# A hybrid decoder layer on one core: adaLN scale first, logits between chunks, sample-state products between z chunks, state stores split

## The edit

The adaLN blocks come in the order scale, scale, shift, shift, with a second row buffer (in `vT`, not yet in use there), so that two blocks' rows are made before their columns. The norm's scale is applied to `hT` when the two scale blocks are there; the shift is added tile by tile, each with a signal to TensorE. The three logit products run between the products of the first three q/k chunks, and the gates of the tokens are worked out after the sixteenth short convolution. Constants that are needed later are loaded after block 5. The z chunks become ordinary chunks ahead of the delta rule, and the 64 sample products alternate with their products, into a bank of their own; VectorE does 56 taps there, and 16 instead of 20 in each level. `UNITS` is laid out anew, with the state updates and the gates earlier. The first half of the new states is stored ahead of the first of the eight late adaLN blocks, the second half ahead of the fourth, and slots are assigned to match.

```diff
-BLOCKS = ([("ada", BW * n) for n in range(4)]
+FIRST = (2, 3, 0, 1)
+BLOCKS = ([("ada", BW * n) for n in FIRST]
...
-         + [(j - B_ADA + 2) % RING for j in range(B_ADA, NB)])
+         + [2, 0, 1, 2, 3, 0, 1, 2, 3, 0, 1, 2])
...
 UNITS = {
-    (0, "gram"): [("z", 0), ("z", 1)],
-    (0, 0, "z"): [("dec", 0), ("z", 2)], (0, 0, "m"): [("z", 3)],
-    (0, 1, "z"): [("sk", 0)], (0, 1, "m"): [("z", 4)],
...
-    (1, 3, "z"): [("ou", 11), ("gc", 6)], (1, 3, "m"): [("ou", 12), ("gc", 7)],
-    (1, 4, "z"): [("ou", 13), ("ou", 14)], (1, 4, "m"): [("ou", 15), ("ln", 0)],
-    (1, 5, "z"): [("rows", 4)], (1, 5, "m"): [("cols", 4), ("ln", 1), ("rows", 5), ("ogs", 0)],
...
+    (0, "gram"): [("gd", 0), ("gd", 1)],
+    (0, 0, "z"): [("tr", 0), ("gd", 2)], (0, 0, "m"): [("gd", 3)],
+    (0, 1, "z"): [("ou", 0), ("gd", 4)], (0, 1, "m"): [("ou", 1)],
...
+    (1, 1, "z"): [("ou", 12), ("gc", 7)], (1, 1, "m"): [("ou", 13), ("rows", 4)],
+    (1, 2, "z"): [("ou", 14), ("cols", 4)], (1, 2, "m"): [("rows", 5)],
+    (1, 3, "z"): [("ou", 15), ("cols", 5)], (1, 3, "m"): [("rows", 6)],
+    (1, 4, "z"): [("cols", 6)], (1, 4, "m"): [("rows", 7), ("ln", 0)],
+    (1, 5, "z"): [("cols", 7), ("rows", 8)], (1, 5, "m"): [("ln", 1), ("cols", 8), ("ogs", 0), ("rows", 9)],
...
 # SyncE
-                if j == B_ADA:
-                    for i in range(2):
-                        sp.wait_ge(*taken(("ou", 8 * i + 7)))
-                        sp.dma_start(O["s_sample"][:, 4096 * i:4096 * (i + 1)], ...
+                if j in (B_ADA, B_ADA + 3):
+                    i = 0 if j == B_ADA else 1
+                    sp.wait_ge(*taken(("ou", 8 * i + 7)))
+                    sp.dma_start(O["s_sample"][:, 4096 * i:4096 * (i + 1)], ...
...
 # TensorE, chunk(n)
+                t = n - C_QK
                 for k in range(KD):
+                    if t == 0:
+                        pe.wait_ge(h_ready, k + 1)
                     mm = pe.matmul(ps[:, n % 2, 0:NT], ring[:, PLACE[j], k, (n % CPB) * P:(n % CPB + 1) * P],
                                    hT[:, k, :], start=(k == 0), stop=(k == KD - 1))
+                    if t < 3:
+                        t0, m = TILES[t]
+                        ba_mm = pe.matmul(ps[0:m, 3, 2 * H * t:2 * H * (t + 1)], hT[:, k, t0:t0 + m], wba[:, k, :],
+                                          start=(k == 0), stop=(k == KD - 1))
...
+                    if n >= C_Z:
+                        x = n - C_Z
+                        sk_mm = pe.matmul(ps[:, 6, 2 * (H * x + k):2 * (H * x + k) + 2], Sd[x // 4][:, H * (x % 4) + k, :],
+                                          kq[:, k, x, :], start=True, stop=True)
...
-            for a in range(4):
-                rows(a)
...
-                    columns(a - 1)
+            rows(0)
+            rows(1)
+            pe.wait_ge(in_cv, 16)
+            columns(0)
+            columns(1)
...
+            rows(2)
+            rows(3)
+            columns(2)
             columns(3)
-            pe.wait_ge(h_ready, 1)
-            for t, (t0, m) in enumerate(((0, P), (P, P), (NPR, NDE))):
-                for k in range(KD):
-                    mm = pe.matmul(ps[0:m, 3, 2 * H * t:2 * H * (t + 1)], hT[:, k, t0:t0 + m], wba[:, k, :],
-                                   start=(k == 0), stop=(k == KD - 1))
...
-            for n in range(C_V, C_END):
+            for n in range(C_V, C_Z):
+                chunk(n)
+            pe.wait_ge(dec_in, 1)
...
+            for n in range(C_Z, C_END):
                 chunk(n)
...
+                if c == 0:
+                    pe.wait_ge(sk_taken, 1)
+                    pe.wait_ge(dbc_copy, 1)
                 for h in range(H):
                     mm = pe.matmul(two(6)[:, h, :], kT[:, h, tok], qT[:, h, tok], start=True, stop=True)
...
 # VectorE
+            for k in range(KD):
+                ins = dve.scalar_tensor_tensor(out=hT[:, k, 0:NPR], in0=hT[:, k, 0:NPR], scalar=cg[:, 0, k, 0:1], in1=row[:, 1, 0:NPR],
+                                               op0=ALU.mult, op1=ALU.mult)
+            lk(ins)
+            dve.wait_ge(chunk_taken, C_QK)
...
+            for k in range(KD):
+                dve.tensor_scalar(hT[:, k, 0:NPR], hT[:, k, 0:NPR], adaT[:, 0, k, 0:1], None, ALU.add).then_inc(h_ready, 1)
...
             for m in range(2 * KD):
                 short_conv(m, C_QK + m)
+            gates_of_tokens()
             dve.wait_ge(gate_in, 1)
...
+            conf_conv(56)
+            sample_delta()
             for c in range(NC):
...
-                    conf_conv(20 if (c, l) < (1, 4) else len(taps))
+                    conf_conv(16 if (c, l) < (1, 4) else len(taps))
...
 # ScalarE: gates_of_tokens() after the sixteenth silu_qkv, z chunks after the v chunks
             silu_qkv(2 * KD - 1)
+            gates_of_tokens()
...
+            for k in range(KD):
+                take(C_Z + k)
+                act.activation(zT[:, k, :], ps[:, k % 2, 0:NT], ACT.Silu).then_inc(chunk_taken, 1)
```

More of the change, by code:

```diff
@@ L72 @@
 _at = 0
-for _name, _n in (("ident", P), ("upper", P), ("levels", LEVELS * P), ("eps", 4)):
+for _name, _n in (("ident", P), ("upper", P), ("eps", 4), ("levels", LEVELS * P)):
     CV[_name] = (_at, _at + _n)
@@ L76 @@
 NCV = _at
+NLATE = CV["levels"][0]
 CX = {}
@@ L101 @@
 PLACE = ([j % RING for j in range(B_Z)] + [j % 2 for j in range(B_Z, B_ADA)]
-         + [(j - B_ADA + 2) % RING for j in range(B_ADA, NB)])
+         + [2, 0, 1, 2, 3, 0, 1, 2, 3, 0, 1, 2])
 COUNT = [PLACE[:j + 1].count(PLACE[j]) for j in range(NB)]
 PRIOR = [max([i for i in range(j) if PLACE[i] == PLACE[j]], default=-1) for j in range(NB)]
-C_QK, C_U, C_V, C_END = 16, 32, 48, 56
+C_QK, C_U, C_V, C_Z, C_END = 16, 32, 48, 56, 64
 UNITS = {
[15 rows of a table removed]
-    (1, 5, "z"): [("rows", 4)], (1, 5, "m"): [("cols", 4), ("ln", 1), ("rows", 5), ("ogs", 0)],
[L125 to L128, removed]
[15 rows of a table added]
+    (1, 5, "z"): [("cols", 7), ("rows", 8)], (1, 5, "m"): [("ln", 1), ("cols", 8), ("ogs", 0), ("rows", 9)],
+    (1, 6, "z"): [("cols", 9)], (1, 6, "m"): [("rows", 10)],
+    (1, "vk"): [("ogb", 0), ("cols", 10)], (1, "u"): [("rows", 11), ("ogb", 1), ("ogb", 2)],
+    (1, "s"): [("pw", 0), ("cols", 11), ("pw", 1), ("ogs", 1), ("pw", 2), ("ogb", 3), ("pw", 3), ("ogb", 4),
+               ("pw", 4), ("pw", 5), ("pw", 6), ("pw", 7)],
 } | {("out", k): [("out", k)] for k in range(KD)}
 UNIT = {u: i for i, u in enumerate([u for at in UNITS for u in UNITS[at]])}
-BLOCK_OF = ({("z", k): B_Z + k // CPB for k in range(KD)} | {("gd", k): B_GDN + k // CPB for k in range(KD)}
+BLOCK_OF = ({("gd", k): B_GDN + k // CPB for k in range(KD)}
             | {("gc", k): B_GCV + k // CPB for k in range(KD)} | {("pw", k): B_PW + k // CPB for k in range(KD)}
-            | {("out", k): B_OUT + k // CPB for k in range(KD)} | {("rows", a): B_ADA + a - 4 for a in range(4, 12)}
-            | {("sk", i): B_STATE + i // 2 for i in range(4)})
+            | {("out", k): B_OUT + k // CPB for k in range(KD)} | {("rows", a): B_ADA + a - 4 for a in range(4, 12)})
 LAST = {}
@@ L269, in build @@
         work_slot = work[:, :, :].rearrange("p (s a) n -> p s (a n)", s=2)
-        slot = [ring_slot[:, 2, :], ring_slot[:, 3, :], spare[:, 0, :], spare[:, 1, :],
-                work_slot[:, 0, :], work_slot[:, 1, :], ring_slot[:, 0, :], ring_slot[:, 1, :]]
+        slot = [ring_slot[:, 3, :], ring_slot[:, 0, :], spare[:, 0, :], spare[:, 1, :],
+                work_slot[:, 0, :], work_slot[:, 1, :], ring_slot[:, 1, :], ring_slot[:, 2, :]]
         rowbuf = [yw[:, 0, :], yw[:, 1, :], G[:, :, :].rearrange("p a n -> p (a n)")]
-        in_c, in_pv, in_cv, in_x, in_mix, in_x2 = (
-            sem(n) for n in ("in_c", "in_pv", "in_cv", "in_x", "in_mix", "in_x2"))
+        in_c, in_pv, in_cv, in_x, in_mix, in_late, in_x2 = (
+            sem(n) for n in ("in_c", "in_pv", "in_cv", "in_x", "in_mix", "in_late", "in_x2"))
         ring_in = [sem(f"ring_in{i}") for i in range(RING)]
@@ L316, in build @@
         in_moe = sem("in_moe")
-        weights_in = [ring_in[2], ring_in[3], sem("spare_in0"), sem("spare_in1"),
-                      sem("work_in0"), sem("work_in1"), ring_in[0], ring_in[1]]
-        before = [16 * PLACE.count({0: 2, 1: 3, 6: 0, 7: 1}[i]) if i in (0, 1, 6, 7) else 0 for i in range(SLOTS)]
+        weights_in = [ring_in[3], ring_in[0], sem("spare_in0"), sem("spare_in1"),
+                      sem("work_in0"), sem("work_in1"), ring_in[1], ring_in[2]]
+        before = [16 * PLACE.count({0: 3, 1: 0, 6: 1, 7: 2}[i]) if i in (0, 1, 6, 7) else 0 for i in range(SLOTS)]
         tm_done = sem("tm_done"); tm_copied = sem("tm_copied"); rows_out = [sem(f"rows_out{i}") for i in range(3)]
@@ L429, in _ @@
                     sp.dma_start(xD[:, :, :, :], A["qkv_state"]).then_inc(in_mix, 16)
[L430 to L433, removed]
+                if j == 5:
+                    sp.dma_start(uD[:, :, :, :], A["glu_state"]).then_inc(in_late, 16)
```

(153 more changed lines are left out.)

63 lines of the change are left out of this document (23 added, 40 removed), and 18 rows, old and new, of the table UNITS.

## The program it belongs to

```python
ada = silu(c) @ w_ada + b_ada
sh1, sc1, gt1, sh2, sc2, gt2 = split(ada, 6)
h = rmsnorm(x, g_pre_mix) * (1 + sc1) + sh1
proj = h @ w_in
qkv_pre, z, b_logit, a_logit, glu, mgate = split(proj, IN_SPLITS)
qkv = silu(causal_dwconv(qkv_ext, w_qkv_conv))       # width 4
q, k = l2norm(q) * DK ** -0.5, l2norm(k)
beta = sigmoid(b_logit)
g = -exp(a_log) * softplus(a_logit + dt_bias)
# prompt: chunked delta rule (two chunks of 128 tokens); sample, per token:
S = S * exp(g)
delta = (v - k @ S) * beta
S = S + outer(k, delta)                              # new state, 8 samples x 8 heads x 128 x 128, an output
o = q @ S
o = o * rsqrt(mean(o * o)) * g_dn_norm * silu(z)
merged = sigmoid(mgate_dn) * o + sigmoid(mgate_cv) * conformer(u)
x = x + gt1 * rmsnorm(merged @ w_out, g_post_mix)    # then the experts on the modulated norm of x
```

## Where the time went without the edit

| | |
|---|---|
| median of 3 runs | 1600.42 us (1599.5 to 1601.95) |
| profiled execution | 1601.76 us, span 1599.9 us |
| PE busy | 1417.5 us (89%) |
| DVE busy | 582.9 us (36%) |
| ACT busy | 274.4 us (17%) |
| HBM | 319 GB/s over the span |
| DMA of expert weights | 198 issues of 2048 KB |

### One profiled run, no edit

How to read it: one execution, slowest core, us unless ns; L and a number is a source line. 1 busy time by engine, 2 the same in 40 slices (tenths; PEclk the granted TensorE clock), 3 DMA queues, 4 the chain that set the end, 5 groups by cost and what they waited for, 6 DMA issues and landing times.

```text
span 1599.9 us, 17465 instructions
## 1 busy us (share of the span) xinstructions
PE 1417.5 (89%) x6825; PEld 771.5 (48%) x6825; DVE 582.9 (36%) x1518; ACT 274.4 (17%) x575; POOL 71.2 (4%) x53
## 2 busy tenths in 40 slices
PE   5999999999799958999989888888699988888886
PEld 2878899877566743343333333233233323323323
DVE  2455987779432162334323112112121211211214
ACT  2324311121241121111111111110011111101111
POOL 1000000234000000000000000000000000000000
PEclk8899998999899968899999999999799999999999
DMA  9432440221675817999999999999999999999993
GB/s 391 193 144 105 158 145 1 82 78 53 268 304 204 351 63 308 403 428 428 426 426 429 426 427 427 427 410 411 426 428 426 428 427 427 427 428 427 427 428 150
DMA packets 40799, 510.72 MB, mean 319 GB/s; under 512 B 5864, under 2 KB 6504, under 8 KB 10512
## 3 DMA queue, kind: packets, MB, share of 16 engines
q1 hardware_dynamic: 36480, 498.06, 74.8%
q0 software_dynamic: 2464, 8.91, 1.5%
q10 hardware_dynamic: 1776, 2.65, 0.5%
HBM read 501.16 MB, written 8.45 MB: 319 GB/s over the span
## 4 chain that ended last, share of the span: by engine, by line
PE 56%; DMA 35%; DVE 4%; issue 3%; ACT 1%; POOL 0%; SPq 0%; ACTq 0%; DVEq 0%; POOLq 0%
DMA ring<-experts_dram 20%; PE ps L806 13%; PE ps L498 9%; PE ps L814 8%; PE ps L546 8%; DMA spare<-experts_dram 7%; DMA work<-experts_dram 6%; PE ps L792 2%; PE ps L685 2%; PE ps L671 1%; PE ps L505 1%; PE ps L688 1%; PE ps L562 1%; PE ps L820 1%; DMA ring<-mix_dram 1%
## 5 line engine op out<-in xcount | busy, mean ns | idle before, releaser
L806 PE MATMUL ps<-ring,XT 128*64 128x512 f32 x1056 | 247.7, 613 | 46.0 <-DMA ring<-experts_dram 45.4
L1686 DVE TENSOR_TENSOR hT<-ps,btab 128x256 f32<-128x256 f32 x64 | 27.2, 425 | 489.2 <-PE ps L820 489.1
L806 PEld LDWEIGHTS ps<-ring,XT 128*64 128x64 f32 x1056 | 74.7, 140 | 205.4 <-issue 142.0
L498 PE MATMUL ps<-hT,ring 128*128 128x264 f32 x640 | 150.0, 395 | 0.0
L806 PE MATMUL ps<-spare,XT 128*64 128x512 f32 x544 | 126.0, 604 | 20.5 <-DMA spare<-experts_dram 20.5
L806 PE MATMUL ps<-work,XT 128*64 128x512 f32 x512 | 119.3, 608 | 27.1 <-DMA work<-experts_dram 16.2
L498 PEld LDWEIGHTS ps<-hT,ring 128*128 128x128 f32 x640 | 124.6, 195 | 22.5 <-issue 0.5
L1621 DVE TENSOR_TENSOR yacc<-yacc,ps 128x264 f32<-128x264 f32 x128 | 54.9, 429 | 177.1 <-PE ps L792 176.0
L814 PE MATMUL ps<-ring,AT 128*64 128x512 f32 x512 | 116.9, 598 | 1.6 <-DMA ring<-experts_dram 1.6
L1295 DVE SCALAR_TENSOR_TENSOR cvT<-uP,pv,cvT 128x256 f32<-128x256 f32 x240 | 99.7, 484 | 0.0
L546 PE MATMUL ps<-hT,ring 128*128 128x264 f32 x384 | 89.8, 389 | 0.0
(11 more groups left out here) (364 smaller groups left out, 1495.3 us busy)
## 6 DMA issues: line engine op xcount, KB each, us to landing
ring<-experts_dram SPq DMA_DIRECT2D x98, 2048.0 KB, 34.8
spare<-experts_dram SPq DMA_DIRECT2D x50, 2048.0 KB, 34.7
work<-experts_dram SPq DMA_DIRECT2D x50, 2048.0 KB, 35.2
ring<-mix_dram SPq DMA_DIRECT2D x32, 2048.0 KB, 8.5
ring<-sdn_dram SPq DMA_DIRECT2D x2, 2048.0 KB, 7.3
s_sample_dram<-ring SPq DMA_DIRECT2D x2, 2048.0 KB, 6.8
hT<-xT_dram SPq DMA_DIRECT2D x1, 1056.0 KB, 9.7
qT<-xT_dram SPq DMA_DIRECT2D x1, 1056.0 KB, 11.2
```

Source lines behind the costliest of these rows:

```text
L498: mm = pe.matmul(ps[:, n % 2, 0:NT], ring[:, PLACE[j], k, (n % CPB) * P:(n % CPB + 1) * P], hT[:, k, :], start=(k == 0), stop=(k == KD - 1))
L806: mm = pe.matmul(ps[CAP * h:CAP * (h + 1), j, :], x, w[:, h * UW + (k % 4) * 512:h * UW + (k % 4 + 1) * 512], start=(k == 0), stop=(k == K ...
L1686: dve.tensor_tensor(glu, both[:, :, 0, :], bias(0), ALU.add).then_inc(chain, 1)
```

## Measured

The kernel now needs 0.71% less time.

The changed kernel takes 1590.44 us (median of 5 runs, 1586.94 to 1592.44). The ratio to the kernel before, whose median is 1600.42 us, is 0.9929, with a 95% interval of 0.9918 to 0.9941: about 11 us faster. The profiled execution took 1586.94 us (span 1585.1 us) and is the quickest of the five, while the one before, at 1601.76 us, lies above its median; so the two traces stand 14.8 us apart in span, and a part of that is not the change.

What follows compares the result with a forecast made beforehand. It took TensorE, with few holes, as the bound up to about 515 us, then the expert weights. Terms: 8.9 + 1.5 + 5 + 2 + 3 - 5.5 - 3 = about 12 us, from 1600.4 to 1588 us; range 1577 to 1598 us.

Steps and rivals of the forecast that it cites:

- The wait for the late adaLN weights: At 411 to 426 us: splitting the state stores removes all 8.9 us of wait, plus about 1.5 us of lost clock.
- The clock of the sample-state products: In a stretch with a clock of 0.83: between wide z products the clock may hold, saving about 3 us.
- The front: At the kernel's start: first chunk begins about 5 us sooner, and logits between chunks cost some 2 us less.
- The token gates: After the sixteenth short convolution, before a product already waiting 3.2 us: table loads, activations and VectorE links add about 5.5 us.
- VectorE: In the levels: less TensorE work beside 16 taps, so VectorE may end some levels last, costing 3 us.
- The strongest way to the other side: VectorE ends nearly all 14 levels last by 1 to 2 us, products between chunks save nothing: 1606 us; slower: chance 0.07.

## Review

### Why the prediction was nearly right in time, with terms that missed both ways

The forecast was 1588 us, in a range of 1577 to 1598; 1590.44 us was measured. The main cause of the gain is twofold: a wait for weights that the split state stores remove (10.4 us, with the split put alone into the kernel before: ratio 0.9935), and a TensorE clock that alternating products keep up (8.3 us, lost when the same products were put back into groups in the changed kernel: ratio 0.9981 instead of 0.9929). About 10 us of this were given back in two places: at the token gates (4.8 us) and at VectorE in the first inverse level of the second token chunk (5.4 us). These were measured in different kernels, each is uncertain by 3 to 4 us, and they need not add: 10.4 + 8.3 - 4.8 - 5.4 gives 8.5 us, and the 3 us up to the measured 11 are not assigned. In the two traces the net gain is mostly clock. From the end of the v chunks to the output projection TensorE is busy for 288.74 instead of 300.44 us with the same work (clock 0.97 instead of 0.93), while its idle time falls only from 17.9 to 14.7 us: 3.16 us of the wait for weights are left, and new waits for VectorE have come.

- **The wait for the late adaLN weights** was forecast at 8.9 us and 1.5 us of clock. The cause was right: in the kernel before, the first of those blocks is issued at 414.03 us, behind the second store, and with the split alone at 371.81 us. Alone, the split took away a wait of 8.48 us and 1.7 us of slow rows behind it. The figure of 8.9 us was misread: it is the longest wait of its row, but it lies at the start of the kernel, and the late one is the other, 8.48 us. The step that failed is that all of it would be gone: in the changed kernel 3.16 us are left, because the rows now come so early that the fourth block, issued right behind the second store, lands too late; with the second store one block later that wait was gone, and the kernel took 1589.31 us, within the uncertainty of the change. The split is also not the only way to close this hole: in the changed kernel with both stores ahead of the late blocks again, and the rows late, no product waited for a block, because the state updates end earlier there. That kernel took 1597.35 us, 6.6 us more than the change, and its trace shows a lower clock (0.90 instead of 0.95 from the second token chunk to the output projection) at the same idle time.
- **The clock of the sample-state products** was forecast at 3 us. This term was mis-sized: it is about 8. The forecast took the stretch with a clock of 0.83 for the whole cost. In the kernel before each of the four groups of narrow products (2 columns each, where a chunk has 264) drags the clock down for the inverse step that follows as well: by the starts in its timeline the four groups took 15.5 us against 14.0 at the full clock, and the four steps behind them 22.9 us against 14.6, so 9.7 us in all. One of those steps in the kernel before:

```profile
258.50 4.00 PE L562 MATMUL ps<-kq,ring 128*128 128x2 f32 x32
262.36 2.05 PE L685 MATMUL ps<-work 128*128 128x128 f32 x8
264.21 1.92 PE L688 MATMUL ps<-work 128*128 128x128 f32 x8
265.92 1.91 PE L685 MATMUL ps<-work 128*128 128x128 f32 x8
267.62 1.44 PE L688 MATMUL ps<-work 128*128 128x128 f32 x8
```

  and the same step in the changed kernel, where the products have gone to the z chunks:

```profile
276.78 1.05 PE L705 MATMUL ps<-work 128*128 128x128 f32 x8
277.67 1.06 PE L708 MATMUL ps<-work 128*128 128x128 f32 x8
```

  By their starts, eight instructions take 0.89 us at the full clock of 2.4 GHz (granted clock 1.00 from 276.78 to 280.40 us) and 1.70 to 1.85 us at 1.2 GHz (0.50 from 262.36 to 267.62 us in the kernel before). The Trainium skill, "TensorE: Matmul & The Clock Gate", section "What's actually happening", says that the array's clock has these two levels and that the lower is the default, which activity lifts; the trace agrees by that factor of 1.9 to 2.1. Apart from the clock, alternating saves nothing: the z and sample products take about 43 us alternating, and four times 7.1 us of z chunks with four times 3.5 us of groups at the full clock are 42.4 us.
- **The front** was forecast at 7 us: 5 by an earlier start and 2 by cheaper logits. In the changed kernel's trace the q/k chunks were done 4.1 us earlier (101.20 against 105.30 us). In the five experiments with the same front they were done only 1.0 to 2.3 us earlier, because there the clock from 15 to 34 us was 0.64 instead of 1.00, and the first chunk began at 37.9 to 38.4 us instead of 34.4. The term was too large by 3 to 6 us.
- **The token gates** behind the last short convolution were forecast to cost 5.5 us. The wait ahead of the prefix sums rose from 3.20 to 8.84 us, 5.64 us. With the gates among the q/k chunks again the wait was 3.20 us, and the kernel took 1585.31 us, 4.8 us less. This term was right, and it more than cancels the front: in the four experiments that keep both, the v chunks end at 209.8 to 210.7 us, where the kernel before has 206.58, so front and gates together cost over 3 us there. In the changed kernel's own profile, with its fast start, they end at 206.92 us.
- **VectorE** was forecast to end some levels last, for 3 us in all. It ended one last: in the first level of the second token chunk TensorE waited 4.41 and 1.51 us and lost clock behind that. There 16 taps stand between VectorE's own boundary work and the state update that frees a PSUM bank. With those 16 taps put ahead of the inverse of the first token chunk, where VectorE was idle for 16.72 us, both waits went and the kernel took 1585.2 us, 5.4 us less. The direction was right, and the size too small.
- **The strongest way to the other side**, VectorE ending nearly all 14 levels last by 1 to 2 us, did not come: TensorE was busy for 137.93 of 138.08 us from 206.92 to 345 us, in which all levels of the first token chunk lie, and of the second chunk's levels one ended that way.

So the total was close because the gain from the clock was taken too low, by about 5 us, and the front, the clearing of the wait and VectorE too favourably, by somewhat more. That these misses nearly cancelled was luck.

### What to carry to other kernels

Where TensorE is busy all the time, read the granted clock beside the busy time: a group of narrow products can cost more in the wide ones behind it than in itself, and spreading it between wide products is then worth more than its own duration suggests. Where one engine issues the transfers in the order of its program, look for what a store that waits for late work holds up behind it; here two stores issued together held up the first late block by 42 us. When work is moved off the front, ask which link it will stand in at its new place: a chain of small activations was hidden among 16 chunks, and cost its whole length behind the last of them.

### What the runs showed of the hardware that was not expected

The clock at the start differs between executions of the same front: 1.00 from 15 to 34 us in one profile and 0.64 in five others, in which the first chunk began 3.5 to 4 us later. A profile that is the quickest of its kernel flatters the change; the ratio of the timed runs is to be trusted.

VectorE's taps can be slower while GpSimd works. Two rows of VectorE in the changed kernel, 16 taps each, without and with GpSimd at work for most of them (GpSimd made four masks in 5.59 us from 360.92 us):

```profile
304.39 6.41 DVE L1322 SCALAR_TENSOR_TENSOR cvT<-uP,pv,cvT 128x256 f32<-128x256 f32 x16
...
361.98 9.58 DVE L1322 SCALAR_TENSOR_TENSOR cvT<-uP,pv,cvT 128x256 f32<-128x256 f32 x16
```

The Trainium skill, "SBUF — State Buffer", section "Who interferes with whom", names a port pair for which a VectorE instruction with two SBUF inputs and a GpSimd instruction that reads SBUF contend; the 3.2 us between the two rows agree with that, though no run here took GpSimd's work away alone. It can fall on the other engine too. Elsewhere in the same trace twelve taps keep their time, and the one GpSimd mask beside them takes 5.15 us, where such a mask otherwise took as little as 1.04 us:

```profile
294.26 4.83 DVE L1322 SCALAR_TENSOR_TENSOR cvT<-uP,pv,cvT 128x256 f32<-128x256 f32 x12
...
294.85 5.15 POOL L1804 TENSOR_TENSOR uD<-xD,cv 64x512 f32<-64x512 f32 x1 [1.99 <-PE ps L585]
```

The three switches of ScalarE's tables took 1.28 us each with the next activation right behind. The changed kernel's timeline:

```profile
104.65 1.28 ACT L974 ACT_TABLE_LOAD   x1
...
105.94 0.22 ACT L974 ACTIVATE tk<-ba 128x24 f32<-128x24 f32 x1
106.18 1.28 ACT L976 ACT_TABLE_LOAD   x1
107.48 0.22 ACT L976 ACTIVATE tk<-tk 128x24 f32<-128x24 f32 x1
```

The Trainium skill, "ScalarE: Activation LUTs", section "What ACT_TABLE_LOAD costs", has about 1.28 us for the load and a drain that makes a switch 2.66 us. The load agrees; three switches at 2.66 us would be 8.0 us, and the three loads with their activations took 4.9 us here, so for these short activations the measured 1.28 us decides.
